# First feed-forward output of a hybrid layer: 512 sample columns per matmul, prompt tokens by rows and transposed

### Which function is being tuned?

```python
D_MODEL = 1024; SEQ = 128; DEC_SEQ = 512; D_FF = 2816; N_MOD = 9

def _swiglu(h, w_in, w_out):
    a, b = jnp.split(h @ w_in, 2, axis=-1)
    return (jax.nn.silu(a) * b) @ w_out

# in reference(): mod = silu(c) @ w_ada + b_ada, once for the prompt (c_ctx) and once for the sample (c)
def _layer(x, mod, ...):
    sh1, sc1, gt1, sh2, sc2, gt2, sh3, sc3, gt3 = jnp.split(mod, N_MOD, axis=-1)
    h = _rmsnorm(x, norm_ffn1) * (1 + sc1) + sh1
    x = x + 0.5 * gt1 * _swiglu(h, w_ffn1_in, w_ffn1_out)
    h = _rmsnorm(x, norm_mix) * (1 + sc2) + sh2
    m, s_f, s_b = _mixer(h, w_mix_in, ...)
    x = x + gt2 * m
    h = _rmsnorm(x, norm_ffn2) * (1 + sc3) + sh3
    x = x + 0.5 * gt3 * _swiglu(h, w_ffn2_in, w_ffn2_out)
```

### What was edited?

The 24 units of the first feed-forward output become 22: two groups c of 512 feature columns, each with 11 units of 2 row tiles of weights. In a unit the sample's 512 tokens stream past four 128x128 blocks of weights (parts 0 to 3, one bank each); for the prompt's 128 tokens (part 4) the tokens are stationary and 512 weight columns stream. So each group fills five banks (`O1_TILE`, `O1_PROMPT`). At a group's end ScalarE copies the prompt's bank to `sa`, TensorE turns it back with four transposes ahead of the last part, and VectorE adds the prompt in four instructions and each of four sample tiles in one. The conditioning's matmuls get banks 2 and 3 and stand one unit earlier. Tiles 4 to 7 of h are made after the last unit, their squares behind the split of the second mixer unit.

```diff
-KO = ((0, 8), (8, 15), (15, 22))
-U_MI = U_F1O + 3 * KD
+UPC = KF // 2
+U_MI = U_F1O + 2 * UPC
+O1_TILE, O1_PROMPT, O1_ADAP, O1_ADAT = ((4, 5, 6, 7), (0, 4, 5, 6)), (0, 1), 2, 3
@@ SyncE: load_out_columns
-                for q in range(3 * KD):
-                    k0, k1 = KO[q % 3]
-                    load_w(u0 + q, q % 2, src[:, k0:k1, P * (q // 3):P * (q // 3) + P], k1 - k0)
+                for q in range(2 * UPC):
+                    c, i = divmod(q, UPC)
+                    load_w(u0 + q, q % 2, src[:, 2 * i:2 * i + 2, OW * c:OW * c + OW], 2, OW)
...
-                        if slot_of[n - 2] == divmod(q - 3, 3):
+                        if slot_of[n - 2] == divmod(q - 2, 3):
@@ TensorE
+            def first_rows(q, part):
+                c, i = divmod(q, UPC)
+                for k in range(2):
+                    if c == 0:
+                        pe.wait_ge(g_rdy, 2 * i + k + 1)
+                    gh, gl = g2_hi[:, 2 * i + k, :], g2_lo[:, 2 * i + k, :]
+                    wh, wl = (w[:, q % 2, OW * k:OW * k + OW] for w in (w_hi, w_lo))
+                    for n, (g, w) in enumerate(((gh, wh), (gl, wh), (gh, wl))):
+                        start, stop = i == 0 and k == 0 and n == 0, i == UPC - 1 and k == 1 and n == 2
+                        if part < 4:
+                            last = pe.matmul(ps[O1_TILE[c][part]][:, :], w[:, P * part:P * part + P], g[:, TP:T],
+                                             start=start, stop=stop)
+                        else:
+                            last = pe.matmul(ps[O1_PROMPT[c]][:, :], g[:, 0:TP], w, start=start, stop=stop)
+                return last
+            def turn_prompt(c):
+                pe.wait_ge(pt_copied, c + 1)
+                for b in range(4):
+                    last = pe.transpose(ps[O1_PROMPT[c]][:, b * P:b * P + P], sa[:, b * P:b * P + P], ident[:, :])
+                last.then_inc(pt_turned, 1)
+            behind = {7: lambda: rows_of(1), 10: lambda: turn_rows(5), 13: lambda: rows_of(2),
+                      16: lambda: (turn_rows(6), rows_of(3)), 19: lambda: (turn_rows(7), rows_of(4))}
+            for q in range(2 * UPC):
+                c, i = divmod(q, UPC)
+                ends = i == UPC - 1
+                pe.wait_ge(lo_ready, U_F1O + q + 1)
+                for n, part in enumerate((4, 0, 1, 2, 3) if q > 0 else (0, 1, 2, 3, 4)):
...
+                    if q == UPC and part < 4:
+                        pe.wait_ge(x_upd, max(part, 1))
+                    last = first_rows(q, part)
+                    if ends and n < 4:
+                        last.then_inc(o1_done, 1)
+                    if ends and n == 2:
+                        turn_prompt(c)
+                last.then_inc(mm_done, 1)
...
+                if q in behind:
+                    behind[q]()
+            pe.wait_ge(x_upd, 4)
+            ada_turn(8, 2, cw_r)
@@ ScalarE
+            def copy_prompt(c):
+                act.wait_ge(o1_done, 4 * c + 1)
+                if c == 1:
+                    act.wait_ge(ssq_rdy, 4)
+                nc.scalar.activation(sa[:, 0:OW], ps[O1_PROMPT[c]][:, :], ACT.Copy).then_inc(pt_copied, 1)
+            for q in range(2 * UPC):
+                slot = divmod(q + 1, 3)
+                if q > 1:
+                    split_out(U_F1O, q + 1)
+                if q % UPC == UPC - 1:
+                    copy_prompt(q // UPC)
...
+                if q == 20:
+                    gained_hi(1, KEPT)
+                if UPC <= q < UPC + 4:
+                    after_ffn1(q - UPC)
+            for j in range(4, KD):
+                act.wait_ge(x_upd, j + 1)
+                gained_hi(1, j)
             split_hi(U_MI + 1, 1, KD, (U_MI + 1) // 2)
-            after_ffn1(KD - 1)
+            for j in range(4, KD):
+                square(KD + j, j, (x_upd, j + 1))
             root(1)
@@ VectorE
+            def residual_prompt(c):
+                dve.wait_ge(pt_turned, c + 1)
...
+                for b in range(4):
+                    j = 4 * c + b
+                    nc.vector.scalar_tensor_tensor(out=x[:, j, 0:TP], in0=ps[O1_PROMPT[c]][:, b * P:b * P + P],
+                                                   scalar=gate[:, 0, j, 0:1], in1=x[:, j, 0:TP], op0=ALU.mult, op1=ALU.add)
+            def residual_tile(j):
+                c, b = divmod(j, 4)
+                if b < 3:
+                    dve.wait_ge(o1_done, 4 * c + 2 + b)
+                else:
+                    dve.wait_ge(mm_done, U_F1O + UPC * (c + 1))
+                nc.vector.scalar_tensor_tensor(out=x[:, j, TP:T], in0=ps[O1_TILE[c][b]][:, :], scalar=gate[:, 0, j, 1:2],
+                                               in1=x[:, j, TP:T], op0=ALU.mult, op1=ALU.add).then_inc(x_upd, 1)
+                dve.wait_ge(x_upd, j + 1)
+                dve.sem_inc(acc_free[0 if j in (0, 1, 2, 4) else 1], 1)
+            for q in range(2 * UPC):
+                slot = divmod(q + 1, 3)
+                if q > 1:
+                    split_out(U_F1O, q + 1)
...
+                for n in range(KD, 5 * KD):
+                    if n % KD > 0 and slot_of[n] == slot:
+                        column_sum(n)
+                if q == 20:
+                    gained_lo(1, KEPT)
+                if UPC <= q < UPC + 4:
+                    after_ffn1(q - UPC)
+                if q == UPC - 1:
+                    residual_prompt(0)
+                    for j in range(4):
+                        residual_tile(j)
+            residual_prompt(1)
+            for j in range(4, KD):
+                residual_tile(j)
+                gained_lo(1, j)
             split_lo(U_MI + 1, 1, KD)
-            after_ffn1(KD - 1)
+            for j in range(4, KD):
+                add_squares(1, j)
             invert(1)
```

More of the change, by code:

```diff
@@ L1088, in strassen @@
                         seven(f, 2 * r + q, q)
[L1090 to L1099, removed]
-            strassen(0)
[L1103 to L1111, removed]
@@ new lines, in _ @@
+            for ready in (c11_rdy, u2_rdy, c21_rdy, c12_rdy):
+                pe.wait_ge(*ready(SE[0] - 2))
+            for q in range(2 * UPC):
[3 more added lines that the diff above has]
+                for n, part in enumerate((4, 0, 1, 2, 3) if q > 0 else (0, 1, 2, 3, 4)):
+                    if q == 0 and part == 4:
+                        pe.wait_ge(*c11_rdy(SE[0] - 1))
+                    if q == UPC and part == 4:
+                        pe.wait_ge(*u2_rdy(SE[0] - 1))
+                    if q == UPC and part < 4:
[6 more added lines that the diff above has]
+                last.then_inc(mm_done, 1)
+                if q == 7:
+                    pe.wait_ge(*c21_rdy(SE[0] - 1))
+                    pe.wait_ge(*c12_rdy(SE[0] - 1))
+                if q in behind:
+                    behind[q]()
@@ L1752, in _ @@
             strassen(0)
-            def swiglu_out(u0, n0, more, x0, after, skip=0, upto=KD, aside=lambda j, b: None):
-                for j in range(upto):
-                    if j >= skip:
-                        split_out(u0, 3 * j + 1)
-                    aside(j, 0)
-                    if j > 0:
-                        after(j - 1)
-                    if j >= skip:
-                        split_out(u0, 3 * j + 2)
-                    aside(j, 1)
-                    if j < KD - 1 or more:
-                        split_out(u0, 3 * j + 3)
-                    aside(j, 2)
@@ L1786, in _ @@
-            swiglu_out(U_F1O, KD, True, 0, after_ffn1, skip=1, aside=columns)
+            def copy_prompt(c):
[9 more added lines that the diff above has]
+                    copy_prompt(q // UPC)
+                if q in (8, 14, 17, 20):
+                    ada_out({8: 5, 14: 6, 17: 7, 20: 8}[q], 256, cw_r, ps[O1_ADAP])
+                if q == 1:
+                    column_first(1)
+                for group in range(2, 5):
+                    if slot_of[KD * group] == slot:
+                        column_first(group)
+                if q == 20:
+                    gained_hi(1, KEPT)
+                if UPC <= q < UPC + 4:
+                    after_ffn1(q - UPC)
@@ L2210, in split_out @@
             def split_out(u0, q):
[L2212 to L2213 removed]
+                split_lo(u0 + q, q % 2, KD)
             def normed(f, k):
@@ L2473, in after_ffn1 @@
             def after_ffn1(j):
[L2474 removed]
+                if j != KEPT:
                     gained_lo(1, j)
[L2476 to L2478 removed]
                 add_squares(1, j)
[L2481 to L2484 removed]
+            for q in range(2 * UPC):
+                slot = divmod(q + 1, 3)
+                if q > 1:
+                    split_out(U_F1O, q + 1)
+                if q in (11, 17, 20):
+                    n = {11: 5, 17: 6, 20: 7}[q]
+                    ada_cols(n, 8 * n, 2, ps[O1_ADAT])
```

78 lines of the change are left out of this document (20 added, 58 removed).

### Where does the old version spend its time?

One profiled execution on the slowest core, in us unless ns is written; L12 is line 12 of the kernel. 1 busy time (PEld: TensorE's weight loads), 2 busy tenths in 40 slices (PEclk: granted clock), 3 DMA queues, 4 the chain that ended last, 5 costly groups with the idle time before them and its releaser, 6 DMA issues.

```text
span 1290.3 us, 23138 instructions
## 1 busy us (share of the span) xinstructions
PE 1271.7 (99%) x8909; PEld 1221.2 (95%) x8909; DVE 929.5 (72%) x1537; ACT 553.6 (43%) x920; POOL 99.9 (8%) x81
## 2 busy tenths in 40 slices
PE   9999999999999999999999999999999999999998
PEld 7889999999999999999999899999999999988886
DVE  5668877787887864666899867557988877771424
ACT  6514543445532224664433554336544343451223
POOL 0000000000000000002433663000000000000000
PEclk9999999999999999999999999999999999999999
DMA  9771423232476745348864552242243423274222
GB/s 372 296 271 31 117 78 98 69 94 63 142 219 189 217 119 142 89 116 192 246 201 100 146 157 83 66 71 78 66 129 97 142 72 98 65 185 103 71 83 98
DMA packets 238101, 170.02 MB, mean 132 GB/s; under 512 B 46305, under 2 KB 209606, under 8 KB 236998
## 3 DMA queue, kind: packets, MB, share of 16 engines
q1 hardware_dynamic: 234964, 165.51, 43.2%
q0 software_dynamic: 1440, 2.62, 1.5%
q10 hardware_dynamic: 1618, 0.81, 0.2%
HBM read 154.32 MB, written 19.83 MB: 135 GB/s over the span
## 4 chain that ended last, share of the span: by engine, by line
PE 80%; DVE 8%; DMA 5%; issue 3%; ACT 2%; POOL 2%; SPq 0%; POOLq 0%; DVEq 0%; ACTq 0%
PE ps L1043 32%; PE ps L850 26%; PE ps L1473 11%; PE ps L1420 3%; DMA d_ex<-d_gc 2%; PE ps L973 1%; DMA w_raw<-in_w_ffn_in 1%; PE ps L1406 1%; DVE cv L2513 1%; DVE w_lo L2109 1%; DVE sub_tmp L2633 1%; DMA cw_raw<-in_w_ada 1%; DVE pn L2178 1%; PE ps L918 1%; POOL Rc L3054 1%
## 5 line engine op out<-in xcount | busy, mean ns | idle before, releaser
L1512 ACT ACTIVATE w_hi<-w_raw 128x1024 fp32r<-128x1024 f32 (+1 forms) x101 | 105.1, 1041 | 308.2 <-PE ps L850 163.4
L2109 DVE TENSOR_TENSOR w_lo<-w_raw,w_hi 128x1024 fp32r<-128x1024 f32 (+1 forms) x101 | 125.5, 1243 | 126.5 <-ACT w_hi L1512 124.4
L850 PE MATMUL ps<-h_hi,w_hi 128*128 128x320 f32 x736 | 171.8, 315 | 0.7 <-DVE w_lo L2109 0.6
L850 PE MATMUL ps<-h_lo,w_hi 128*128 128x320 f32 x736 | 169.5, 311 | 0.0
L850 PE MATMUL ps<-h_hi,w_lo 128*128 128x320 f32 x736 | 169.2, 311 | 0.0
L850 PEld LDWEIGHTS ps<-h_hi,w_hi 128*128 128x128 f32 x736 | 123.6, 189 | 5.1 <-issue 4.9
L1043 PE MATMUL ps<-T_hi,S_hi 128*128 128x320 f32 x408 | 126.0, 309 | 0.0
L1043 PE MATMUL ps<-T_hi,S_lo 128*128 128x320 f32 x408 | 126.0, 309 | 0.0
L1043 PE MATMUL ps<-T_lo,S_hi 128*128 128x320 f32 x408 | 125.9, 309 | 0.0
L850 PEld LDWEIGHTS ps<-h_hi,w_lo 128*128 128x128 f32 x736 | 124.6, 189 | 0.0
L850 PEld LDWEIGHTS ps<-h_lo,w_hi 128*128 128x128 f32 x736 | 124.3, 189 | 0.0
(11 more groups left out here) (393 smaller groups left out, 2896.3 us busy)
## 6 DMA issues: line engine op xcount, KB each, us to landing
w_raw<-in_w_ffn_in SPq DMA_DIRECT2D x50, 512.0 KB, 4.8
cw_raw<-in_w_ada SPq DMA_DIRECT2D x40, 512.0 KB, 4.3
w_more<-in_w_ffn_in SPq DMA_DIRECT2D x34, 512.0 KB, 4.9
ada_w<-in_w_ada SPq DMA_DIRECT2D x16, 1024.0 KB, 8.8
w_raw<-in_w_ffn_out SPq DMA_DIRECT2D x30, 512.0 KB, 3.8
w_raw<-in_w_mix_in SPq DMA_DIRECT2D x28, 512.0 KB, 4.5
w_raw<-in_w_ffn_out SPq DMA_DIRECT2D x16, 448.0 KB, 3.9
w_raw<-in_w_mix_out SPq DMA_DIRECT2D x8, 512.0 KB, 3.8
```

The source lines that it names most:

```text
L850: last = pe.matmul(to[a_slot][b], w, m[:, k0 + k, part[b]], start=start and k == 0 and n == 0, stop=stop and k == kt - 1 and n == 2)
L1512: nc.scalar.activation(w_hi[:, slot, 0:kt * P], w_raw[:, slot, 0:kt * P], ACT.Copy).then_inc(hi_ready, 1)
L2109: nc.vector.tensor_tensor(w_lo[:, slot, 0:kt * P], w_raw[:, slot, 0:kt * P], w_hi[:, slot, 0:kt * P].bitcast(F32), ALU.subtract).then_inc( ...
```

### What were the times without the change?

| | us |
|---|---|
| three runs | 1294.21, 1291.15, 1294.83 |
| median | 1294.21 |
| the profiled execution, its own time | 1292.09 |
| its span in the trace | 1290.3 |
| TensorE busy in the span | 1271.7 |
| VectorE busy | 929.5 |
| ScalarE busy | 553.6 |

### What did the forecast say?

TensorE, busy 99% of the span, was taken as the bound. Terms of -5.5, -0.6, +0.9, +0.9 and +8.2 gave +4.0 us unrounded, forecast 1298.2 us as a median, range 1293.0 to 1303.0.

### What happened to the run time?

Run time stayed within half a per cent, up by 0.5%.

The changed kernel takes **1299.35 us** (median of 8 runs, 1296.95 to 1301.39), the kernel before in the same series 1294.07 us (8 runs, 1288.83 to 1295.83). The ratio is 1.005, 95% interval 1.0036 to 1.0064: slower by 0.5%, 5.3 us. The forecast was 1298.2 us with a range of 1293.0 to 1303.0. The execution that was profiled took 1301.39 us with a span of 1299.6 us, 9.3 us longer than the span of before. So 5.3 us is what the change costs; the other 4.0 us belong to this one execution.

A forecast was written before the change was run, and what follows sets the result against it.

The forecast's parts named there:

- the case given the highest chance: End of the stage costs what was counted and TensorE's clock stays full: 1298.2 us, chance 0.40.
- Rival 1: TensorE's clock falls to half at the new pause behind the stage: 2.3 us more, 1300.5 us, chance 0.28.
- The matmuls and the transposes: First feed-forward output: 1056 matmuls of 320 columns become 660 of 512, -5.5 us; eight more transposes, +0.9 us.
- turning: Eight more transposes for the prompt's 128 tokens in the first feed-forward output hold TensorE back: +0.9 us.
- the old wait: TensorE's only wait in the stage before, for a w_lo, may go: -0.6 us, between 0 and that.
- the change of groups: From unit 10 to 11, part 0 waits for VectorE's residuals (x_upd 1): +0.9 us, between 0 and 2.
- The end of the stage: Tiles 4 to 7 become ready together, so the second mixer unit starts later: +8.2 us, at least 5, at most 10.
- ring: Behind the stage each of tiles 4 to 7 passes residual, h_hi on ScalarE, then h_lo: 2.8 us a tile.
- The local sum: All terms in and just behind the stage together: +4.0 us unrounded.
- Rival 2: Lateness is taken back in the mixer's waits, such as QKp: 1289.6 us if all, about 1294 if half; chance 0.10.
- Rival 3: VectorE falls behind in the second group, units 12 to 15 wait for splits: 1 to 5 us more, chance 0.08.
- Rival 4: Handovers or order hide half of the ring: +4 in place of +8.2 us, 1294.1 us, no change, chance 0.14.

The follow-up runs named there:

- its other trace: The kernel before with ten idle matmuls added on TensorE ahead of its second mixer unit: 1298.46 us, ratio 1.0053.
- three series: The changed kernel measured three times without an edit, each against the kernel before: 1299.35, 1299.85 and 1297.35 us, ratios 1.005, 1.005 and 1.0037.

### Why was the prediction right, and where its steps were off?

The time (1298.2 forecast, 1299.35 measured), its sign and the range held; the case given the highest chance did not happen alone. Rival 1 came on top of it, and about half of its price (2.15 us) was made up for by a term that I had costed 1.1 us too high. So it is partly luck that the time came out this close. By the steps:

- **The matmuls and the transposes.** Right. The distance of two 512-wide matmuls is 0.2266 us in both forms (473.96, 474.19, 474.41 with the tokens stationary), and the stage's 161.1 us became 156.7, -4.46; matmuls, turning and the old wait had been put at -5.5, +0.9 and -0.6, and the change of groups at +0.9, in all -4.3. Four transposes cost what was forecast: 0.36 us (478.04 to 478.40), and 0.09 us more at the matmul behind them (478.40 to 478.71, the first 0.31 in place of 0.23). The old wait was worth 0.8 us, not 0.6, with the slow pair behind it. With these sizes and the change of groups (next point) the stage should have gained about 5.0 us and it gained 4.5. The rest is matmuls 0.23 to 0.24 us apart in some places, such as the twelve behind the last transposes (2.86 us, 478.40 to 481.26); what causes them is not shown. And the old stage itself varies: against its other trace, with 160.6 us and no wait, the gain is 3.9 us.
- **The change of groups.** The mechanism was right, the size was not: part 0 of unit 11 starts 0.45 us behind the last matmul of the part ahead of it, in place of 0.23, and the matmul after it another 0.34 us later, so the step cost 0.3 us, not 0.9. One cause is a slip: 4 x 1.36 + 0.44 + 1.36 + 1.36 adds up to 8.6, not 8.4. Measured from the start of unit 10 (393.89), TensorE came to the step at 8.9 (402.78) and tile 0's residual ended at 9.1 (402.95), where 9.3 was forecast.
- The Trainium skill's page "TensorE: Matmul & The Clock Gate", section "Back-to-back issue gap", gives 2.5 ns beyond the columns. My working left out that the section gives this for an isolated matmul; for a stream of weight loads and matmuls it gives about 131 ns at 512 columns. The trace agrees with neither for this kernel: 512 columns at 2.4 GHz are 213.3 ns, and 226.6 were seen, 13 ns more. By the rule of 2.5 ns the term would have been 1.0 us in place of 5.5.
- **The end of the stage.** The mechanism was as described, ring and sums both, and the term was mis-sized: 7.1 us in place of 8.2. The step that failed is "the parts end at 1.36, 2.72, 4.08, 5.43, the transposes at 5.87, the last part at 7.23". The transposes stand behind three parts, at 4.08 us from the start of unit 21 (473.96 to 478.04), not behind four; the diff's line `if ends and n == 2` says so, and I misread it (the text on the change has them ahead of the last part; they stand ahead of the last two). The prompt's residuals started at 4.7 us, not 6.1, and everything behind them came earlier. The ring's 2.8 us per tile (2.76) and the wait for the squares (2.7, put at about 3.5) are in the trace; of the waits for h_lo two of 1.2 and 1.6 us were left of three.
- **Rival 1, the clock.** It happened, but not at the pause that I had in mind. Around the end of the second of two pauses, 1.2 and 1.6 us long, the clock falls: it is 0.74 in the window from 490 (that pause ends at 490.9) and 0.50 from 492 to 500 us, the 1.2 GHz level; the third pause, of 2.7 us, begins at 492.9, with the clock already down. The second mixer unit takes 9.42 us in place of 7.27 (493.92 to 501.19 before): +2.15, against the 2.3 us taken from the first microseconds. The Trainium skill's section "HAM oscillation — how this bites in real kernels" on the same page says that pauses between bursts put the engine back to half clock. The trace agrees. Its pauses up to the fall, 1.2 and 1.6 us, are shorter than the waits of 3 to 5 us in the page's example. I had this rival at 0.28 with the rule and a pause of 3.5 us in my own working, which was too low.
- **The local sum.** +4.0 was forecast. Measured are -4.46 for the stage, +7.09 from its end to the second mixer unit and +2.15 in that unit, which is the 4.78 us of distance.
- **Rival 2, taken back in the mixer.** Not seen in the medians. In three series the changed kernel's distance is 4.0 to 4.8 us over that of before and its median 5.3, 6.5 and 5.2 us over: nothing was taken back. The shorter wait for QKp that this rival counted on is in one trace of three (0.2 us), and there 2.6 us are taken back behind the distance; in the other two the wait is longer than before.
- **Rival 3** (VectorE late in units 12 to 15): no wait for a w_lo lies in the stage. **Rival 4** (a shorter ring): the ring is as counted.

In what the measurements can tell, the forecast's middle was 1.2 us low on the median, and the chance of 0.50 for slower was the largest one.

### What carries over to other kernels?

When a stage is regrouped so that several outputs finish together, the gain in the stage is the easy part of the sum; cost the first consumer too, with the order in which each in-order queue takes the tiles. Two queues that hand a tile back and forth should each do its whole batch (all residuals, then all second parts), or every tile pays both latencies. And a reduction that nobody needs until the end of a unit belongs in the middle of that unit: these two edits, of a few lines, turned +0.5% into -0.24%.

### What did the runs show of the hardware that was not expected?

- A single pause of 3.03 us behind steady work took the granted clock down to 0.50 for about 6 us, and the fall came before the pause was over. With only the two waits of 1.15 and 1.61 us it fell too, for a shorter time (0.83, 0.50, 0.81 in windows of 2 us from 490 to 496), so waits much shorter than the pause that the forecast feared are enough when they follow one another. In the changed kernel the moment varied: in two traces the clock fell in the window from 490, around the end of the second wait, in the third only in the window from 492, in the third wait. The fall cost 1.5 to 2.4 us of distance.
- A plain float32 matmul of 256 columns is two instructions of 0.22 us in the trace (twenty for ten, 4.62 us). Whoever uses it as a filler has to count it twice.
- Ten accumulating transfers took 33.4 to 37.9 us in executions of the same kernel, and the spans of two such executions were 8.4 us apart: a change of this size can't be read from the spans of two single profiles.
- With idle matmuls in TensorE's program, ScalarE's copy of the norms some 370 us later starts 1.8 to 4.4 us behind the matmuls that release it, in six traces of six; without them 0.75 us, in seven of seven. The cause is not known.
